# Routing by token tile and half, bias parts made in the mixer, and a new order of the first expert loads

### What is the reference?

```python
h = rms_norm(x, mix_norm)
z = h @ w_in + b_in                     # 1024 x 5632
za, zb, zu, zv, zg = split(z)           # pool | conv | sgu u | sgu v | three gates
ya = multiscale_pool(za) @ pool_w * pool_scale
yb = silu(layer_norm(depthwise_conv31(a * sigmoid(gate))))
yc = u * (tril(sgu_w) @ layer_norm(v) + sgu_b)
merged = sum_k sigmoid(zg_k) * (y_k @ branch_w[k] + branch_b[k])
x = x + merged @ w_out

h = rms_norm(x, moe_norm)
top_val, top_idx = top_k(h @ router_w + router_b, 4)
gate = softmax(top_val)
for e in range(32):                     # tokens that chose e
    g, l = split(h @ w_up[e] + b_up[e]) # 1024 x 2048
    act = min(g, 7) * sigmoid(1.702 * min(g, 7)) * (clip(l, -7, 7) + 1)
    x += gate_e * (act @ w_down[e] + b_down[e])

x = x + sigmoid(rms_norm(x, ple_norm) @ ple_gate_w) * (p @ ple_proj_w)
return rms_norm(x, final_norm)
```

### What does the change do?

The tiles `gated`, `yb_hi` and `yc_hi` move from the upper ring slots to `work`, and one up unit of expert 1 is loaded at the fifth branch unit of the mixer, after waits for `ycT_ready` and `var_done`. After the mixer's last units, the second up unit of expert 0 is loaded in two halves, and the projection weights follow the first fill in place of the point behind 14 experts. The up biases are loaded and their three parts made in the mixer on ACT and DVE. The v chunk is loaded by halves of its rows, with 512-column products. GpSimd multiplies the gain `moe_norm` into the router weights, the tokens are transposed as they are, and the product, the logits and the choice go by token tile; the first expert's selection, gather and transposition go ahead of the gate weights, the last two in halves. Short filler products on PE (`keep_clock_up`) become fewer.

```diff
-        gated = spare[:, 0:1024].rearrange("p (g t) -> p g t", g=4)
+        gated = work[:, 2048:3072].rearrange("p (g t) -> p g t", g=4)
...
-        yb_hi = nc.alloc_sbuf_tensor_at("yb_hi", [P, CT, T], F32R, offset=temp_at + 1088 * 4)
-        yc_hi = nc.alloc_sbuf_tensor_at("yc_hi", [P, CT, T], F32R, offset=temp_at + 2176 * 4)
+        yb_hi = nc.alloc_sbuf_tensor_at("yb_hi", [P, CT, T], F32R, offset=work_at)
+        yc_hi = nc.alloc_sbuf_tensor_at("yc_hi", [P, CT, T], F32R, offset=work_at + 1024 * 4)
...
-                    col = CHUNKS[u // 2][1]
+                    name, col = CHUNKS[u // 2]
+                    if name == "v":
+                        rows = (u % 2) * 512
+                        return w_in[0, rows:rows + 512, col:col + 512].rearrange("(c p) n -> p c n", p=P)
...
+                if u == BRANCH_UNIT0 + 4:
+
+                    sp.wait_ge(ycT_ready, 1)
+                    sp.wait_ge(var_done, 1)
+                    load_up(1, 2, 1)
                 if u == BRANCH_UNIT0 + 5:
 
-                    sp.wait_ge(ycT_ready, 1)
                     sp.wait_ge(w_used, BRANCH_UNIT0 + 2)
                     load_up(1, 3, 1)
...
             load_down(0, 0)
-            load_up(1, 2, 1)
-            for c in range(MIX_SLOTS // 2):
-                sp.wait_ge(w_used, MIX_UNITS - MIX_SLOTS + 2 * c + 2)
-                load_up(0, c, 0)
+            sp.wait_ge(w_used, MIX_UNITS - 2)
+            load_up(0, 0, 0)
+            rows = expert_w_up[0, 0].rearrange("(c p r) n -> p c r n", p=P, r=UP_ROWS)
+            for r in range(UP_ROWS):
+                landed = first_row_loaded if r == 0 else up_loaded[1]
+                sp.wait_ge(w_used, MIX_UNITS - 1 + r)
+                sp.dma_start(up_ring[:, UP_ROWS + r, :], rows[:, 1, r, :]).then_inc(landed, 16)
             for c in range(HI_SLOT // 2, TEMP_SLOT // 2):
                 load_up(1, c - UP_UNITS, 1)
+            sp.wait_ge(b_parts_ready, 1)
+            sp.dma_start(b_rest[:, :].rearrange("p (c n) -> p c n", c=2),
+                         ple_proj_w[0].rearrange("(c p) n -> p c n", p=P)).then_inc(ple_proj_loaded, 16)
...
-            pool.wait_ge(bup_loaded, 16 * BIAS_PARTS)
-            nc.gpsimd.tensor_scalar(b_rest[0:BIAS_PARTS * N_EXP, D:2 * D], b_rest[0:BIAS_PARTS * N_EXP, D:2 * D],
-                                    1.0, None, ALU.add).then_inc(b_shifted, 1)
+            pool.wait_ge(mats_loaded, 64)
+            pool.wait_ge(prm_ready, 2)
+            nc.gpsimd.tensor_tensor(rw[:, :, :], rw[:, :, :],
+                                    prm[:, ROW["moe_norm"]:ROW["moe_norm"] + KT].unsqueeze(2).to_broadcast([P, KT, N_EXP]),
+                                    ALU.mult).then_inc(rw_ready, 1)
...
+                if n == 7:
+
+                    for part in range(BIAS_PARTS):
+                        act.dma_start(b_rest[N_EXP * part:N_EXP * (part + 1), :], expert_b_up[0]
+                                      ).then_inc(bup_loaded, 16)
...
+            rows = slice(0, BIAS_PARTS * N_EXP)
+            act.wait_ge(bup_loaded, 16 * BIAS_PARTS)
+            own(nc.scalar.activation(b_rest[rows, D:2 * D], b_rest[rows, D:2 * D], ACT.Identity, bias=ones[rows, 0:1]))
+            nc.scalar.activation(b_parts[rows, :], b_rest[rows, :], ACT.Copy).then_inc(b_rounded, 1)
...
+            def round_rest(part):
+
+                rows = slice(N_EXP * part, N_EXP * (part + 1))
+                return nc.scalar.activation(b_parts[rows, :], b_rest[rows, :], ACT.Copy)
+
             split(BRANCH_UNIT0 + 8)
+            act.wait_ge(b_rest_ready, 1)
+            round_rest(2).then_inc(b_rounded, 1)
             split(BRANCH_UNIT0 + 9)
-
-
-            for part in range(BIAS_PARTS):
-                act.dma_start(b_rest[N_EXP * part:N_EXP * (part + 1), :], expert_b_up[0]).then_inc(bup_loaded, 16)
+            round_rest(1).then_inc(b_rounded, 1)
+            nc.scalar.activation(small[:, 34:35], eps, ACT.Sqrt)
             act.dma_start(b_down[0], expert_b_down[0, :, 0:512]).then_inc(bdown_loaded, 16)
+            act.wait_ge(b_rest_ready, 2)
+            round_rest(2).then_inc(b_parts_ready, 1)
...
+            def token_root(a):
+
+                nc.scalar.activation(rms[:, a:a + 1], ssq[:, a:a + 1], ACT.Sqrt, bias=eps,
+                                     scale=1.0 / D).then_inc(rms_ready, 1)
+
+            def router_columns(a, half):
+
+                nc.scalar.activation(rT[:, a, 4 * half:4 * half + 4, :].rearrange("p k t -> p (k t)"),
+                                     ps[:, 2 * a + half, :], ACT.Copy).then_inc(rt_act, 1)
+
+            def normalise(a):
+
+                act.wait_ge(rstd_ready, a + 1)
+                nc.scalar.activation(xs[:, a, :], x_sb[:, a, :], ACT.Copy, scale=rstd[:, a:a + 1]).then_inc(xs_ready, 1)
+
+            act.wait_ge(x_ready, 1)
+            square_sum(0)
+            token_root(0)
+            for half in range(2):
+                act.wait_ge(routT_done, half + 1)
+                router_columns(0, half)
+            act.wait_ge(routT_done, 4)
+            router_columns(1, 1)
+            act.wait_ge(x_ready, 3)
+            square_sum(1)
+            token_root(1)
             for a in range(TT):
-                act.wait_ge(x_ready, a + 1)
-                square_sum(a)
-            act.wait_ge(xsT_done, 2)
-            scale_high(0, ROW["moe_norm"])
-            root().then_inc(rms_ready, 1)
-            act.wait_ge(logits_done, 1)
+                normalise(a)
+            act.wait_ge(logits_done, 2)
             act.dma_start(b_down[1], expert_b_down[0, :, 512:1024]).then_inc(bdown_loaded, 16)
-            act.wait_ge(top_ready, 1)
-            nc.scalar.activation(top_e[:, :, :], top_e[:, :, :], ACT.Exp).then_inc(top_exp, 1)
-            act.wait_ge(b_shifted, 1)
-            nc.scalar.activation(b_parts[0:BIAS_PARTS * N_EXP, :], b_rest[0:BIAS_PARTS * N_EXP, :], ACT.Copy
-                                 ).then_inc(b_rounded, 1)
 
             def copy_picked(q):
 
-                act.wait_ge(gather_done, q + 1)
+                act.wait_ge(gather_done, q + 2)
                 nc.scalar.activation(picked[:, :].rearrange("p (c r n) -> p c n r", c=2, r=UP_ROWS),
                                      ps[:, GATHER, :].rearrange("p (c n r) -> p c n r", c=2, r=UP_ROWS),
                                      ACT.Copy).then_inc(picked_ready, 1)
 
-            copy_picked(0)
+            def copy_picked_half(c):
+
+                return nc.scalar.activation(picked[:, 256 * c:256 * (c + 1)].rearrange("p (r n) -> p n r", r=UP_ROWS),
+                                            ps[:, (GATHER, ACTT)[c], 0:256].rearrange("p (n r) -> p n r", r=UP_ROWS),
+                                            ACT.Copy)
+
+            for c in range(2):
+                act.wait_ge(gather_done, c + 1)
+                copy_picked_half(c).then_inc(picked_ready, 1)
+            act.wait_ge(top_ready, 1)
+            nc.scalar.activation(top_e[:, :, :], top_e[:, :, :], ACT.Exp).then_inc(top_exp, 1)
+            nc.scalar.activation(small[:, 34:35], eps, ACT.Sigmoid)
...
+            rows = slice(0, BIAS_PARTS * N_EXP)
+            dve.wait_ge(b_rounded, 1)
+            nc.vector.tensor_tensor(b_rest[rows, :], b_rest[rows, :], b_parts[rows, :], ALU.subtract
+                                    ).then_inc(b_rest_ready, 1)
             gate_branch(4)
             merged_low(0)
             split(BRANCH_UNIT0 + 7)
...
-            for a in range(TT):
-
-                if a == 0:
-                    dve.wait_ge(w_out_done, 1)
-                else:
-                    dve.wait_ge(w_used, MIX_UNITS)
-                nc.vector.tensor_tensor(x_sb[:, a, :], x_sb[:, a, :],
-                                        ps[:, 4 + 2 * a:6 + 2 * a, :].rearrange("p a b -> p (a b)"),
-                                        ALU.add).then_inc(x_ready, 1)
...
-            dve.wait_ge(logits_done, 1)
-            for a in range(TT):
-                own(nc.vector.scalar_tensor_tensor(out=logits[:, a, :], in0=ps[:, 5, N_EXP * a:N_EXP * (a + 1)],
-                                                   scalar=rstd[:, a:a + 1], in1=rb[:, :], op0=ALU.mult,
-                                                   op1=ALU.add))
-            for a in range(TT):
-                own(nc.vector.max(top[:, a, :], logits[:, a, :]))
-                own(nc.vector.max_index(top_i[:, a, :], top[:, a, :], logits[:, a, :]))
+            rows = slice(2 * N_EXP, 3 * N_EXP)
+            dve.wait_ge(b_rounded, 2)
+            nc.vector.tensor_tensor(b_rest[rows, :], b_rest[rows, :], b_parts[rows, :], ALU.subtract
+                                    ).then_inc(b_rest_ready, 1)
+
+            dve.wait_ge(w_out_done, 1)
+            nc.vector.tensor_tensor(x_sb[:, 0, :], x_sb[:, 0, :], ps[:, 4:6, :].rearrange("p a b -> p (a b)"),
+                                    ALU.add).then_inc(x_ready, 1)
+            dve.wait_ge(w_used, MIX_UNITS)
+            for h in range(2):
```

(251 more changed lines are left out.)

90 lines of the change are left out of this document (42 added, 48 removed).

### What does the profiler show before the change?

The page is one execution under the profiler, slowest core; times in us unless marked ns, Lnnn a source line. Parts: engine busy times, 40 slices in busy tenths (PEclk is TensorE's granted clock), DMA queues, the critical chain, the costliest instruction groups (busy, mean ns, idle before and its releaser), DMA issues.

```text
span 1164.9 us, 14465 instructions
## 1 busy us (share of the span) xinstructions
PE 1108.5 (95%) x5855; PEld 536.1 (46%) x5855; DVE 417.4 (36%) x708; ACT 239.4 (21%) x323; POOL 22.4 (2%) x32
## 2 busy tenths in 40 slices
PE   8999999899999999999999899999999999999897
PEld 8999998533333333333333333333333333333336
DVE  6799996722222222222222222222222222222227
ACT  5555462311111111111111111111111111111127
POOL 3000000000000000000000000000000000000011
PEclk9999999999999999999999999999999999999999
DMA  9864568999999999999999999999999999999991
GB/s 304 305 213 154 181 243 307 370 416 428 428 428 428 428 428 429 429 428 428 428 429 429 426 429 429 429 428 430 428 429 429 429 429 426 429 426 428 429 398 58
DMA packets 58703, 447.62 MB, mean 384 GB/s; under 512 B 4147, under 2 KB 26923, under 8 KB 33739
## 3 DMA queue, kind: packets, MB, share of 16 engines
q1 hardware_dynamic: 57524, 443.65, 92.2%
q0 software_dynamic: 672, 1.99, 0.5%
q10 hardware_dynamic: 471, 1.47, 0.4%
HBM read 446.05 MB, written 1.05 MB: 384 GB/s over the span
## 4 chain that ended last, share of the span: by engine, by line
PE 57%; DMA 34%; DVE 4%; ACT 2%; issue 1%; SPq 1%; POOL 0%; DVEq 0%; POOLq 0%; ACTq 0%
DMA down_ring<-in_expert_w_down_dram 19%; PE ps L1778 18%; PE ps L1819 15%; DMA up_ring<-in_expert_w_up_dram 13%; PE ps L1591 6%; PE ps L1601 3%; PE ps L1832 3%; PE ps L1726 3%; DMA up_ring<-in_ple_gate_w_dram 2%; PE ps L1933 2%; PE ps L1675 1%; DVE w_lo L440 1%; ACT hT L863 1%; PE ps L1807 1%; PE ps L1789 1%
## 5 line engine op out<-in xcount | busy, mean ns | idle before, releaser
L1778 PE MATMUL ps<-up_ring,hT 128*64 128x512 f32 x2048 | 448.9, 593 | 11.8 <-DMA up_ring<-in_expert_w_up_dram 11.0
L1778 PEld LDWEIGHTS ps<-up_ring,hT 128*64 128x64 f32 x2048 | 150.0, 137 | 302.3 <-issue 276.2
L1819 PE MATMUL ps<-down_ring,hT 128*64 128x512 f32 x992 | 232.8, 612 | 27.8 <-DMA down_ring<-in_expert_w_down_dram 21.2
L1344 DVE TENSOR_SCALAR work<-ps 128x512 f32<-128x512 f32 x32 | 22.1, 692 | 499.6 <-PE ps L1789 499.6
L1819 PEld LDWEIGHTS ps<-down_ring,hT 128*64 128x64 f32 x992 | 68.8, 140 | 168.5 <-issue 143.1
L1330 DVE TENSOR_TENSOR x_sb<-x_sb,ps 128x1024 f32<-128x1024 f32 x64 | 78.2, 1221 | 186.8 <-PE ps L1832 181.7
L859 ACT ACTIVATE work<-ps 128x512 f32<-128x512 f32 x31 | 18.5, 597 | 378.3 <-PE ps L1789 378.3
L440 DVE TENSOR_TENSOR w_lo<-up_ring,w_hi 128x2048 fp32r<-128x2048 f32 x32 | 73.0, 2283 | 6.8 <-ACT w_hi L704 5.9
L704 ACT ACTIVATE w_hi<-up_ring 128x2048 fp32r<-128x2048 f32 x31 | 59.2, 1914 | 78.0 <-PE ps L1601 44.3
L1591 PE MATMUL ps<-h_hi,w_hi 128*128 128x256 f32 x304 | 74.2, 284 | 0.0
L1591 PE MATMUL ps<-h_lo,w_hi 128*128 128x256 f32 x304 | 73.7, 283 | 0.0
(11 more groups left out here) (269 smaller groups left out, 815.6 us busy)
## 6 DMA issues: line engine op xcount, KB each, us to landing
up_ring<-in_expert_w_up_dram SPq DMA_DIRECT2D x127, 2048.0 KB, 26.9
down_ring<-in_expert_w_down_dram SPq DMA_DIRECT2D x63, 2048.0 KB, 21.6
up_ring<-in_w_in_dram SPq DMA_DIRECT2D x21, 1024.0 KB, 5.2
up_ring<-in_branch_w_dram SPq DMA_DIRECT2D x6, 1024.0 KB, 4.9
up_ring<-in_w_out_dram SPq DMA_DIRECT2D x4, 1024.0 KB, 6.1
up_ring<-in_ple_gate_w_dram SPq DMA_DIRECT2D x4, 1024.0 KB, 25.2
up_ring<-in_expert_w_up_dram SPq DMA_DIRECT2D x2, 1024.0 KB, 39.4
down_ring<-in_expert_w_down_dram SPq DMA_DIRECT2D x2, 1024.0 KB, 21.1
```

The costliest lines, as they stand in the source:

```text
L1778: ins = nc.tensor.matmul(ps[64 * g:64 * g + 64, GLU + side, :], xe[:, j, k % 4, k // 4, :], w[:, D * side + 512 * g:D * side + 512 * (g + 1)],
L1819: last = nc.tensor.matmul(ps[64 * g:64 * g + 64, Y, :], actT[:, r, c, :], down_units[:, c, D * r + 512 * g:D * r + 512 * (g + 1)], start=( ...
```

### How long did it take before?

| what | value |
|---|---|
| time, median of 3 | 1167.3 us |
| profiled execution, its own time | 1166.66 us |
| its span | 1164.9 us |
| PE busy | 1108.5 us (95%) |
| DVE, ACT busy | 417.4 us (36%), 239.4 us (21%) |
| moved by DMA | 447.62 MB, mean 384 GB/s |
| chain that ended last | PE 57%, DMA 34%, DVE 4%, ACT 2% |

### Faster or slower?

The kernel needs nearly the same time, 0.36% less.

The changed kernel takes 1164.05 us, median of 16 runs (1161.22 to 1165.45), against 1167.3 us for the kernel before, also 16 runs. The ratio is 0.9964, 95% interval 0.9956 to 0.9972: a gain of 0.36%, some 4 us by the ratio and 3.25 us by the medians. The profiled executions took 1166.66 us before and 1164.12 us after, with spans of 1164.9 and 1162.4 us.

The account below looks back on a forecast made before the run. Transfers were taken to bound the kernel from the first expert on; fill 9.0 us plus projection 2.45 us made 11.4, less about 2 us for the mixer, about 9 us gain: 1158.5 us, 8 times in 10 between 1152.5 and 1165.

Parts of the forecast that it names:

- The frame: Expert stream: transfers bound the kernel from the first expert on, DMA full at 428 GB/s between 260 and 700 us.
- counter-term: Mixer: one bias subtraction on 2048 columns ahead of the fifth branch product on DVE may end the mixer about 2 us later.
- Routing: Residual addition to first up product: 18.9 us should shrink to 9 to 10, first unit free near 218 to 220.
- The early unit: Fill: one 2.1 MB up unit goes out in the mixer, taking 4.9 us at 428 GB/s off the fill.
- The end of the fill: Behind the last mixer product 6.3 MB stay, 14.7 us; fill ends near 219 instead of 225.4, no stall behind.
- Projection: Later expert stream: 1.05 MB of projection weights leaves it, worth 2.45 us.

### Why the gain was smaller than predicted

The forecast was 1158.5 us, a gain of 8.8 us, with a range of 1152.5 to 1165. The kernel takes 1164.05 us against 1167.3, a gain of 3.25 us: the direction held, and the time lies inside the range, 1 us from its slow end. The frame, that the end is set by when the stream of expert weights becomes unbroken and by how many bytes are then left, held too. What failed are the sizes of its terms. The first expert starts at 222.41 us (223.43 before), where the forecast's own terms put it at about 216 (9.5 us of routing behind 204.54, and 2 us for the mixer). Of these 6.4 us, 2.0 are in the mixer and 4.4 in the routing.

**The main cause of the small gain: the mixer ends 4.0 us later, which gives back most of the 5.0 us that the routing gained, and the loads behind it hang on its end.** PE ended the last product of the mixer's output matrix w_out at 205.42 us before and at 209.38 after. The forecast had seen the first half of this, one 2.2 us bias subtraction on VectorE ahead of the fifth branch product, and put 2 us on it. It had not seen what the longer wait does to PE (TensorE): after 3.02 us with nothing to do PE was granted 1.2 GHz in place of 2.4 from about 186.1 to 189.5 us, and 16 products took 5.54 us in place of 3.92. This is where the prediction's counter-term was too small: 2 us stood for what measured 4.0.

With that one subtraction moved behind the mixer's last low part, the mixer ends at 204.97 us, the first expert starts 5.6 us earlier in the profile and the span falls from 1162.4 to 1156.9 us. The kernel takes 1161.43 us, ratio 0.9946 (0.9933 to 0.9958) to the kernel before, against 0.9964 (0.9956 to 0.9972) for the change as made. These intervals touch; two other kernels with the same move have ratios of 0.9929 (up to 0.9946) and 0.9925 (up to 0.9941), clear of the change as made. With 24 filler products in the gap instead, and the subtraction left where it was, the clock stays at 2.4 GHz, the 16 products take 3.96 us, and the kernel takes 1162.57 us (ratio 0.9958, 0.9946 to 0.997).

The two levels can be read in single products. At the low level 128x512 products start 0.43 us apart, at the high level 0.23 us (16 of them take 3.63 us, 0.227 us each), as these rows of the timeline show, two of the changed kernel and two of the one with fillers.

```profile
187.24 0.63 PE L1791 MATMUL ps<-w_hi,m_hi 128*128 128x512 f32 x1
187.66 0.63 PE L1791 MATMUL ps<-w_hi,m_lo 128*128 128x512 f32 x1
```

```profile
186.84 0.39 PE L1791 MATMUL ps<-w_hi,m_hi 128*128 128x512 f32 x1
187.07 0.40 PE L1791 MATMUL ps<-w_hi,m_lo 128*128 128x512 f32 x1
```

The Trainium skill, "TensorE: Matmul & The Clock Gate", section "Wait — 56ns, not 53.3ns?", gives 426.7 and 215.7 ns between starts of 512-column products at the two levels. The trace agrees with the first within its rounding and shows some 11 ns more at the second.

**Routing: right in kind, too small in size.** The forecast let the routing shrink until the first expert starts 9 to 10 us after the first residual addition, at about 214 us if the mixer kept its end; from the last w_out product that is 8.6 us. The routing takes 18.0 us from there before, 13.0 us in the changed kernel and 11.9 us with the mixer's end back at 205.0 us, where the first expert starts at 216.85 us. So 3.3 us were missing at the full clock, and in the profiled execution of the changed kernel a second drop of the clock adds another 1.1 us at the gather (3.10 us in place of 1.96). The forecast had no sum of steps for its 9 to 10 us. The chain of the kernel with the subtraction moved has one: 6.9 us of PE, 3.8 of VectorE, 0.6 of ScalarE and 0.7 between them. Cutting the gather in two halves makes PE's part no shorter: 16 products of 256 columns take 1.96 us, as 8 of 512 columns took 1.95.

**The early unit: this term was worth nothing.** The fill, the loads that fill the ring slots before the first expert, was to be shorter by a 2.1 MB unit that goes out in the mixer, 4.9 us at 428 GB/s. With the unit put back at the mixer's end the kernel takes 1163.55 us against 1164.05, and with the subtraction off the chain as well its ratio is 0.9925 against 0.9946, so nothing was lost either time, within some 1 us. The error was to count bytes and not idle time. Between the down unit of expert 0 (issued at 191.29) and the last loads (209.78) every load waits for a slot that w_out frees, and the transfers are busy for 0.74 of the time from 190 to 212 us. Bytes taken out of that stretch leave a longer gap and don't bring the next load forward: with the unit back in it the share is 0.89. What is left behind the last w_out product is set by the slots, not by what was loaded ahead.

**The end of the fill: forecast near 219 us, measured at about 226.5.** Of these 7.3 us (from 219.2), 4.0 are the mixer's later end. Another 2.4 are the loads behind the last w_out product: 17.1 us in place of the forecast 14.7, since in the two us from 209 only 33 and 156 GB/s were moved, just after the last slots came free. The remaining 0.9 is that the forecast counted from 204.54, while the last w_out product ended at 205.42. The standstill behind the fill shrank from some 2.5 us to 0.6, so transfers start again at about 227.1 us, 1.1 us earlier than before (228.2), where the forecast had them some 7 us earlier with the mixer's 2 us counted in.

**Projection: right in kind, too large.** Taking 1.05 MB out of the later stream was put at 2.45 us. With the load put back behind 14 experts the kernel takes 1164.94 us, 0.9 us more, with overlapping intervals (0.9963 to 0.9982 against 0.9956 to 0.9972); from the first up product to the landing of the last gate weights it is 1.6 us more in the one profile of each. In the two spans the gain of the change is 2.5 us: 1.0 from an expert stream that starts earlier and 1.4 from a shorter one. The medians, 3.25 us apart, add run to run differences.

**The frame held, with one limit.** From the first expert on, the time is nearly fixed. The landing of the last gate weights comes 911.4 us after the first up product in the kernel before, 910.0 us in the changed one and 909.9 us with the subtraction off the chain; where only the start moved, by 5.6 us, this length moved by 0.1. Over the profiles of all the kernels it is 909.4 to 911.6 us. The limit shows with the subtraction moved and the early unit put back: there the transfers are full from 206 to 232 us (422 GB/s), without a standstill, so what was left to gain lay at the mixer's end and in the bytes, and no longer in the routing. No run tests this with a shorter routing.

One thing stays open. The profiles give the moved subtraction 5.5 us, the medians of its batch 2.6 us, and two other kernels with the same move have ratios of 0.9929 and 0.9925. Its worth therefore lies between 2 and 4.5 us. Why single executions of one kernel spread by 4 us was not settled. The granted clock goes with it: of 11 executions of the kernel before, the six longest (1168.92 to 1172.21 us) have mean clocks of 0.987 to 0.990, the five shortest (1166.21 to 1167.7 us) 0.990 to 0.993. Drops of the clock that come in some executions are a candidate; no trace of a long execution shows where they fall.

### What carries over to other kernels?

Work moved into a stage is free only if the engine that takes it isn't the one on the chain there; ask of every spare slot which engine the next stage waits for, and count in the clock that an idle TensorE can lose, which here nearly doubled the price of a 2.2 us pass. A load made earlier is worth at most the transfer time that it takes out of a stretch in which the queue is never idle (here 0.9 to 1.6 us of 2.45), and was worth nothing where each next load waited for its slot anyway. Sum the steps of a stage before giving it a length. When a stream is full from some point to the end, time the change by when that point is reached, and find what frees the first slot.

### What did the runs show of the hardware?

- A PE that stood idle for 3.02 us ran its next 16 products of 128x512 in 5.54 us in place of 3.92. The low clock (0.50) lasted from about 186.1 us, 0.4 us after the first of them, to about 189.5. With the early up unit put back the gap was 3.03 us and the 16 products took 5.55. With the projection load put back the gap was 3.57 us, the clock was at 0.50 already from 185 to 186 us, within the gap, and the 16 products took 6.36 us. So the price varied from 1.6 to 2.4 us.
- With 0.69 us of idleness at the same place (the kernel before), with 0.83 us (the subtraction moved), and with 2.78 us of fillers in the gap, the clock stayed at 1.00.
- The drop at the gather came in one of seven profiles with the same routing on PE or nearly so, behind waits of up to half a microsecond between small products: the same chain of short products lost the clock in one profile and kept it in six.
